# Hybrid decoder layer on eight cores: outputs and prefix tiles in front of the last state input

## The diff under test

TensorE's and ScalarE's order in the first block is changed: `state_in(0, 1, x)` comes ahead of the K matmuls (L521), the last state input of a pair (1, 1) comes behind the first output and tile of the pair before, and all six outputs of a pair have a tile behind them. Prefix tiles 4 and 5 are loaded into hTx slots 5 and 6 instead of 0 and 1; xw's second, third and fourth pair and the GLU weights wg have other halves in other places, and so other counts that they wait for. wg is loaded in two halves.

```diff
--- before.py
+++ after.py
@@ -191,14 +191,14 @@
             return [at(o, "%s_%d" % (name, i), [128, 8, 512], BF16) for i, o in enumerate(offsets)]
 
         xw = [halves("xw%d" % i, *o) for i, o in enumerate((
-            (base + 34816, mix_base + 27648), (base + 43008, base + 67584),
-            (base + 34816, base + 76800), (base + 43008, base + 67584)))]
+            (base + 34816, mix_base + 27648), (base + 67584, base + 43008),
+            (base + 34816, base + 51200), (base + 67584, base + 43008)))]
         XPAIR = [1, 2, 3, 0]
         wkv = [xw[3], halves("wkv1", base + 51200, base + 59392)]
         wqg = [halves("wqg0", base + 34816, base + 76800), halves("wqg1", base + 18432, base + 26624)]
         hTx = [at(o, "hTx%d" % i, [128, 16, 128], BF16) for i, o in enumerate(
             (base, base + 4096, base + 8704, base + 12800, mix_base + 23040, base + 43008, base + 47104))]
-        XSLOT = [(4, 5, 6, 4)[i] if i < 4 else i % 2 if i < 16 else i % 4 for i in range(32)]
+        XSLOT = [4 + i % 3 if i < 6 else i % 2 if i < 16 else i % 4 for i in range(32)]
         XUSE = [XSLOT[:i + 1].count(XSLOT[i]) for i in range(32)]
         s_kvw = [sem("wkv%d_in" % i) for i in range(2)]
         s_qgw = [sem("wqg%d_in" % i) for i in range(2)]
@@ -206,6 +206,10 @@
         s_xtab = [sem("xtab%d_in" % i) for i in range(3)]
         x_p, x_s, xa_k, xa_v, xa_R, xd_k, xd_c, xd_R = [sem("pre_" + x) for x in (
             "kv_proj", "state", "k_ev", "v_ev", "R_hi", "k_rot", "k_chain", "R_lo")]
+
+        def load_glu(g, half):
+            g.dma_start(out=wg[:, half * 4:half * 4 + 4], in_=w_glu[half * 512:half * 512 + 512, :].rearrange(
+                "(k p) c -> p k c", p=128)).then_inc(s_wg, 16)
 
         def load_half(g, w, done, hp, part, half):
             for x in range(2):
@@ -327,10 +331,10 @@
                     sp.wait_ge(s_hst[i], 16 * (3 if i < 5 else 2))
                 for n in range(32):
                     if n in (1, 2):
-                        sp.wait_ge(s_si, 8)
-                    elif n == 3:
-                        sp.wait_ge(x_p, 1)
-                    elif n in (4, 5):
+                        sp.wait_ge(s_si, 6 + n)
+                    elif n in (3, 4, 5):
+                        sp.wait_ge(x_p, n - 2)
+                    elif n in (6, 7):
                         sp.wait_ge(s_y, 6)
                     elif n in (18, 19):
                         sp.wait_ge(s_y, 12)
@@ -367,23 +371,25 @@
                 for i in range(6):
                     g.wait_ge(s_hst[i], 16 * (3 if i < 5 else 2))
                 load_half(g, xw[0], s_kvw[1], XPAIR[0], 0, 1)
-                g.wait_ge(s_si, 8)
-                g.wait_ge(x_p, 3)
+                g.wait_ge(s_y, 6)
                 load_half(g, xw[1], s_kvw[0], XPAIR[1], 0, 0)
-                g.wait_ge(s_y, 6)
+                g.wait_ge(x_p, 6)
                 load_half(g, xw[1], s_kvw[0], XPAIR[1], 0, 1)
                 g.wait_ge(x_p, 8)
                 load_half(g, xw[2], s_kvw[1], XPAIR[2], 0, 0)
-                g.wait_ge(s_y, 12)
+                g.wait_ge(s_si, 12)
                 load_half(g, xw[2], s_kvw[1], XPAIR[2], 0, 1)
                 g.wait_ge(x_p, 16)
                 for half in range(2):
                     load_half(g, xw[3], s_kvw[0], XPAIR[3], 0, half)
                 g.wait_ge(s_si, 16)
-                g.dma_start(out=wg[:], in_=w_glu.rearrange("(k p) c -> p k c", p=128)).then_inc(s_wg, 16)
+                load_glu(g, 1)
                 g.wait_ge(x_p, 24)
+                load_glu(g, 0)
+                g.wait_ge(s_y, 12)
                 for half in range(2):
                     load_half(g, wqg[0], s_qgw[0], 0, 1, half)
+
 
             @block.tensor
             def _(pe):
@@ -510,6 +516,8 @@
                 state_in(0, 0, 0)
                 state_in(0, 0, 1)
 
+                state_in(0, 1, 0)
+                state_in(0, 1, 1)
                 for ct in range(8):
                     pe.wait_ge(s_Cop, ct + 1)
                     if ct >= 2:
@@ -521,30 +529,25 @@
                             ins = pe.matmul(ps[4 + ct % 2][q * 32:(q + 1) * 32, 0:256], Bq[:, ct * 4 + q, r, :],
                                             Cop[:, ct * 4 + q, 0:8, r, :], start=(r == 0), stop=(r == 1))
                     ins.then_inc(s_k, 1)
-                state_in(0, 1, 0)
-                state_in(0, 1, 1)
-                for part in range(2):
-                    for x in range(2):
-                        state_in(1, part, x)
+                state_in(1, 0, 0)
+                state_in(1, 0, 1)
+                state_in(1, 1, 0)
                 for cp in range(4):
                     n = XFROM[cp]
-                    more = cp < 2
-                    if more:
-                        state_in(cp + 2, 0, 0)
-                    for g in range(4):
+                    for g in range(6):
+                        if g == 4 and cp < 2:
+                            state_in(cp + 2, 0, 1)
+                        if g == 5 and cp < 2:
+                            state_in(cp + 2, 1, 0)
                         out(cp, g)
                         if n + g < XFROM[cp + 1]:
                             pre_tile(n + g)
-                    if more:
-                        state_in(cp + 2, 0, 1)
-                    out(cp, 4)
-                    if more:
-                        state_in(cp + 2, 1, 0)
-                    out(cp, 5)
-                    for i in range(n + 4, XFROM[cp + 1]):
+                        if g == 0 and cp < 3:
+                            state_in(cp + 1, 1, 1)
+                        if g == 1 and cp < 2:
+                            state_in(cp + 2, 0, 0)
+                    for i in range(n + 6, XFROM[cp + 1]):
                         pre_tile(i)
-                    if more:
-                        state_in(cp + 2, 1, 1)
                 pre_state(31)
 
             @block.scalar
@@ -647,6 +650,8 @@
                     a.activation(out=f, in_=f, func=AF.Sin, scale=2 * math.pi).then_inc(s_abs, 1)
                     a.wait_ge(s_abs, 2 * i + 2)
                     a.activation(out=g, in_=g, func=AF.Sin, scale=-2 * math.pi, bias=small[:, 13:14]).then_inc(s_E, 1)
+                evict(0, 1, 0)
+                evict(0, 1, 1)
                 for ct in range(8):
                     a.wait_ge(s_k, ct + 1)
                     a.wait_ge(s_zero, 8 + ct // 4)
@@ -655,32 +660,27 @@
                                            in_=ps[4 + ct % 2][q * 32:(q + 1) * 32, 0:256].rearrange("p (n c) -> p n c", n=8),
                                            func=AF.Copy)
                     ins.then_inc(s_kev, 1)
-                evict(0, 1, 0)
-                evict(0, 1, 1)
                 a.wait_ge(s_frac, 4)
                 for ct in range(8):
                     a.activation(out=diag[:, ct, 0, :], in_=ident_f[:], func=AF.Copy, scale=dsm_t[:, ct:ct + 1]).then_inc(s_diag, 1)
                     a.activation(out=diag[:, ct, 1, :], in_=ident_f[:], func=AF.Copy, scale=dlo[:, ct:ct + 1]).then_inc(s_diag, 1)
-                for part in range(2):
-                    for x in range(2):
-                        evict(1, part, x)
+                evict(1, 0, 0)
+                evict(1, 0, 1)
                 for cp in range(4):
                     n = XFROM[cp]
-                    more = cp < 2
-                    for g in range(4):
+                    if cp < 3:
+                        evict(cp + 1, 1, 0)
+                    for g in range(6):
                         gelu(cp, g)
                         if n + g < XFROM[cp + 1]:
                             pre_evict(n + g)
-                    if more:
-                        evict(cp + 2, 0, 0)
-                        evict(cp + 2, 0, 1)
-                    gelu(cp, 4)
-                    gelu(cp, 5)
-                    for i in range(n + 4, XFROM[cp + 1]):
+                        if g == 0 and cp < 3:
+                            evict(cp + 1, 1, 1)
+                        if g == 3 and cp < 2:
+                            evict(cp + 2, 0, 0)
+                            evict(cp + 2, 0, 1)
+                    for i in range(n + 6, XFROM[cp + 1]):
                         pre_evict(i)
-                    if more:
-                        evict(cp + 2, 1, 0)
-                        evict(cp + 2, 1, 1)
                 pre_R(3)
 
             @block.vector
@@ -1083,7 +1083,7 @@
 
             @block.tensor
             def _(pe):
-                pe.wait_ge(s_wg, 16)
+                pe.wait_ge(s_wg, 32)
                 for n in range(24):
                     m, (t0, t1) = n // 3, TS[n % 3]
                     if n >= 2:
```

## What the kernel has to compute

```python
# one layer; u, q, k, v, g are column ranges of h @ w_in
bu = einsum('nlgh,gph->lngp', ug, b_bar);  bu[0] += lam_bar * x0
_, xs = associative_scan(lambda i, j: (a_j*a_i, a_j*b_i + b_j), (a, bu))   # S5 states
y = real(einsum('lngp,ghp->nlgh', xs, c)) + d * u
y = gelu(y);  y = y * sigmoid(y @ w_glu + b_glu)
# retention, chunk by chunk
r_new = r * chunk_decay + einsum('bhmd,bhme->bhde', rotary(k) * k_decay, v)
```

## Where the time went without the edit

| what | value |
|---|---|
| time before, median of 3 (lowest, highest) | 2043.78 us (2043.47, 2043.95) |
| the profiled execution's own time; its span | 2043.22 us; 2041.6 us |
| spans of the eight cores | 2024.1 to 2041.6 us |
| busy: PE, DVE, ACT, POOL | 1842.6, 846.1, 462.2, 295.3 us |
| L504, prefix tiles: x512, mean of one matmul | 121.0 us, 392 ns |
| L504: idle before | 17.2 us, DMA xw<-w_in 10.6 |
| L451, state inputs: x1024, busy; idle before | 26.8 us; 44.5 us, ACT wzs 28.5 |
| xw<-w_in, quarter of a pair's weights, issue to landing | 9.4 us |
| hTx<-hT_d, issue to landing | 5.2 us |

### Its profile

One profiled execution on the slowest core, in us unless ns is written; L12 is line 12 of the kernel. 1 busy time (PEld: TensorE's weight loads), 2 busy tenths in 40 slices (PEclk: granted clock), 3 DMA queues, 4 the chain that ended last, 5 costly groups with the idle time before them and its releaser, 6 DMA issues.

```text
span 2041.6 us, 32403 instructions; the slowest of 8 cores (2024.1 to 2041.6 us)
## 1 busy us (share of the span) xinstructions
PE 1842.6 (90%) x12056; PEld 1011.8 (50%) x12056; DVE 846.1 (41%) x1566; ACT 462.2 (23%) x1090; POOL 295.3 (14%) x296
## 2 busy tenths in 40 slices
PE   1789557798999999799999999999999999999997
PEld 0456433344545545345555554554555455545653
DVE  6478877774355555315342123112211321131127
ACT  3454532222344444204200000000000000000024
POOL 4001101010133332110101210220121012101100
PEclk9899669899999999899999999999999999999999
DMA  9753047495558448455559880985398269809604
GB/s 199 175 157 123 25 79 157 108 205 138 122 63 107 61 49 165 122 115 55 91 54 125 103 103 11 136 121 64 52 145 113 22 96 120 112 4 124 63 22 165
DMA packets 316522, 207.89 MB, mean 102 GB/s; under 512 B 219472, under 2 KB 287440, under 8 KB 312656
## 3 DMA queue, kind: packets, MB, share of 16 engines
q0 software_dynamic: 271440, 111.16, 46.9%
q1 hardware_dynamic: 44928, 94.65, 14.9%
HBM read 289.12 MB, written 27.82 MB: 155 GB/s over the span
## 4 chain that ended last, share of the span: by engine, by line
PE 57%; ACT 0%; issue 0%; DVE 0%; DVEq 0%; ACTq 0%
PE ps L1525 34%; PE ps L1549 17%; PE ps L1502 6%; PE ps L266 0%; PE ps L1538 0%; DVE actT L1590 0%; ACT sil L1640 0%; ACT sqs L1646 0%; DVEq L1447 0%; ACT mixT L298 0%; ACT small L1653 0%; DVE small L1613 0%; DVE small L1616 0%; DVEq L1589 0%; ACTq L1639 0%
## 5 line engine op out<-in xcount | busy, mean ns | idle before, releaser
L1525 PE MATMUL ps<-mixT,wgu 128*128 128x384 bf16 x4224 | 689.0, 326 | 1.5 <-ACT mixT L298 1.3
L1525 PEld LDWEIGHTS ps<-mixT,wgu 128*128 128x128 bf16 x4224 | 413.1, 98 | 275.9 <-issue 1.8
L1549 PE MATMUL ps<-w,actT 128*128 128x512 bf16 x1584 | 342.8, 379 | 9.6 <-DVE actT L1590 9.6
L1590 DVE TENSOR_TENSOR actT<-sil,ps 128x384 bf16<-128x384 f32 x132 | 73.2, 555 | 598.2 <-ACT sil L1640 598.2
L1559 DVE TENSOR_TENSOR xn<-xn,ps 128x512 f32<-128x512 f32 x252 | 171.9, 687 | 260.7 <-PE ps L1549 177.0
L1640 ACT ACTIVATE sil<-ps 128x384 f32<-128x384 f32 x132 | 64.8, 491 | 908.2 <-PE ps L1525 908.2
L1549 PEld LDWEIGHTS ps<-w,actT 128*128 128x128 bf16 x1584 | 154.5, 98 | 197.3 <-issue 11.8
L1476 POOL DMA_DIRECT2D wgu<-w_f x88 | 101.0, 1153 | 596.5 <-PE ps L1525 533.3
L411 PE MATMUL ps<-ring,wblk 128*128 128x384 bf16 (+1 forms) x768 | 127.2, 327 | 13.8 <-DMA wblk<-w_in 11.9
L504 PE MATMUL ps<-xw,hTx 128*128 128x512 bf16 x512 | 121.0, 392 | 17.2 <-DMA xw<-w_in 10.6
L1196 PE MATMUL ps<-wqg,hTo 128*128 128x512 bf16 x576 | 135.8, 379 | 0.0
(11 more groups left out here) (227 smaller groups left out, 1658.7 us busy)
## 6 DMA issues: line engine op xcount, KB each, us to landing
wgu<-w_f POOLq DMA_DIRECT2D x88, 512.0 KB, 9.2
w<-w_f POOLq DMA_DIRECT2D x11, 2048.0 KB, 17.1
xa<-xs SPq DMA_DIRECT2D x17, 1024.0 KB, 8.7
hTx<-hT_d SPq DMA_DIRECT2D x32, 512.0 KB, 5.2
xw<-w_in POOLq DMA_DIRECT2D x20, 512.0 KB, 9.4
xn<-xs SPq DMA_DIRECT2D x9, 1024.0 KB, 9.2
y<-yo SPq DMA_DIRECT2D x18, 512.0 KB, 2.7
hT_d<-ring SPq DMA_DIRECT2D x17, 512.0 KB, 8.4
```

Source lines behind the costliest of these rows:

```text
L1525: ins = pe.matmul(ps[pb + x][:, 0:cn], wgu[fc % 3][:, k, x, :], h2T[:, k, c0:c0 + cn], start=(k == 0), stop=(k == 15))
L1549: ins = pe.matmul(ps[4 + cb][:], actT[k][:, ri * 128:(ri + 1) * 128], w2[k // 4][:, k % 4, cb * 512:(cb + 1) * 512], start=(k == 0), stop= ...
L1590: v.tensor_tensor(out=actT[fi][:, c0:c0 + cn], in0=sil[n % 2][:], in1=ps[(n % 2) * 2 + 1][:, 0:cn], op=ALU.mult).then_inc(s_act, 1)
```

## A guess before measuring

No single engine was taken to set the pace between 222 and 501 us; TensorE's waits push the end. Start, slots, third pair and short waits make 32 us, less 6 us given back: 26 us, so 2018 us, range 2006 to 2031.

## Measured

The kernel now needs 1.0% less time.

| | before | after |
|---|---|---|
| median of 4 (lowest, highest) | 2043.87 us (2043.47, 2149.46) | 2026.97 us (2024.48, 2029.0) |
| profiled execution's time; span | 2043.22; 2041.6 us | 2027.57; 2026.0 us |
| mean span of the eight cores, profiled execution | 2034.8 us | 2018.0 us |
| busy: PE, DVE, ACT, POOL | 1842.6, 846.1, 462.2, 295.3 us | 1842.0, 846.0, 462.0, 296.3 us |

The ratio after to before is 0.9899, 95% interval 0.9852 to 0.9947; the two medians alone give 0.9917, well inside that interval.

The account below looks back on a forecast made before the run.

Parts of the forecast that it names:

- The bottleneck: Between 222 and 501 us no single engine sets the pace; every wait of TensorE there pushes the end.
- The start: Start of the stage: first output right behind Xb, 10 us, and VectorE's wait of 4.1 us gone; together 14 us.
- The spacing of the later state inputs: Short waits between state inputs, some 4 us in all, go as well.
- The waits on slots and the third pair: Ahead of tile 4 about 5 us go, 1 or 2 return at tile 6; third pair's second half: 10.6 us go whole.
- What was given back: At tile 8, a wait of 6 us for the second pair's halves, now issued two tiles before use.
- VectorE's room: VectorE waits 48.5 us for tiles now, so it has room to follow a faster TensorE.
- The other side: Late second pair stalls tile 8; VectorE's fixed order passes it to later outputs: about 2055 us; slower 0.05.

## Review

### Why the prediction was right in its direction and range and wrong in several of its terms

The forecast was 2018 us with 2006 to 2031; the kernel took 2026.97 us, 16.9 us less than before where 26 us less was forecast. The main cause of the gain is that TensorE no longer stands still in the recurrence stage for evictions, tiles and weights that other work can cover: in the mean of eight cores the stage went from 273.0 to 256.2 us, with 25.4 us less of waits for evictions of state inputs and K, 5.1 us less for transposed tiles and none of the 7.2 us for the third pair's weights, against 8.2 us of a new wait for Xb (the states that the outputs need), 10.0 us for the second pair's weights and 4.0 us more for VectorE. The parts are told below by the mean span of the eight cores, each against the kernel before on the same chip; they were measured on three sets of executions and carry an uncertainty of some us.

**The bottleneck was read rightly.** The prediction said that no engine alone sets the pace and each wait of TensorE in this stage pushes the end. With the third pair's second half alone put back in its old place, the stage from one pair's first output to the next one's took 12.5 us more, nothing of that was absorbed behind it, and the mean span was 9.8 us longer (the profiled stage compares two chips, the mean spans don't). With the K matmuls alone put back in front of the own inputs, VectorE's 4.1 us came back, the first output was 3.6 us later, and the mean span was 3.3 us longer.

**The start was mis-sized, the first term that failed.** The prediction took 10 us for the first output directly behind Xb and 4 us for VectorE's earlier start, 14 us together. The first output did come 13.5 us earlier, but that was not the gain. With the start alone moved in the kernel before, the stage was 5.4 us shorter and the mean span 9.8 us, not 14. The state inputs that stood between Xb and the first output were not removed but moved behind it, with a wait for an eviction still between them, and the outputs behind such waits ran at half clock (13.1 us of outputs between the first outputs of pairs 0 and 1, against 10.8). Only the standstill that the output and the tile now cover is a gain. The time of an event had been read; the sum needed the idle time of the engine.

**The spacing of the later state inputs was under-sized.** The prediction gave 4 us for short waits between them, without rows. With the last state inputs of pairs 2 and 3 alone put back in front of the outputs, the stage was 7.3 us longer and the mean span 6.0 us, with two waits of 2.5 us for ScalarE's evictions in it.

**The waits on slots and the third pair went as forecast.** Tile 4's wait for its slot went, with 0.9 us coming back at tiles 6 and 7 (6.8 to 0.9 us between the first outputs of pairs 0 and 1); the slots were not put back alone, so what this is worth at the end is argued from the waits. The third pair's wait went whole; it was put at 10.6 us from the slowest core, and its mean over eight cores was 7.2 us.

**What was given back was under-sized.** The prediction estimated 6 us at tile 8 for the second pair's late weights. It was 10.0 us in the mean and 6.1 to 14.3 us by core, and on the slowest core the tile then ran at half clock, 6.35 us against 3.62. The four quarters, issued from 315.07 to about 320 us there, took 12.3 to 23.2 us each (median 17.5), and the last landed at 343 us. The estimate had started from a median of 9.4 us over all such loads, and on the slowest core of the kernel before the same four, issued in two pairs 13 us apart, took a median of 8.4 us. With three quarters of these weights left out the wait vanished; the stage was 7.6 us shorter and the mean span 12.6 us. Issuing the third pair's load later did not help (mean wait 9.5 against 9.9 us on the same four cores), so it isn't mainly that load which stretches it. Whether it is the four in a row, the tile loads beside them or the later issue was not tried. The Trainium skill, in "DMA: Bandwidth & Descriptors" under "SWDGE vs HWDGE vs iDMA", says that only one queue is allocated for transfers issued from GpSimd; the trace of the kernel before agrees, as from 215 to 515 us all 12.58 MB of GpSimd's weight loads stand in one queue, and the tile loads in another.

**VectorE's room was not free.** The prediction took VectorE's 48.5 us of waits as room to follow. It followed on the whole, but TensorE's waits for its keys and Rlo (the low part of the retention state) rose from 5.2 to 9.3 us, 2.7 of the 4.0 us ahead of pair 1's first output. On one core VectorE has no wait longer than 0.3 us from 276 to 322 us and rotates tile 5's keys behind the last part of the next Xb; TensorE waits 3.05 us for them, and the tile behind takes 5.30 us where others take 3.62. So on this short stretch VectorE sets the pace, though the waits summed over the stage said that it had room. With the wait at tile 8 gone these waits were 9.8 us and with the wait at tile 16 back 7.9 us. Whether another place for the rotation in VectorE's order would remove them was not tried.

**The other side.** A stall at tile 8 that spreads through VectorE's fixed order was named as the way to a slower kernel. The stall is there, and it makes VectorE wait 15.9 us for that tile, but with the stall gone the pair's first output came 12.5 us earlier and the end 7.6 to 12.6 us, so it was not multiplied.

The misses are mostly to one side: the start was put 4.2 us too high, what was given back 6.6 us too low, and VectorE at nothing where it took 4.0 us; the spacing, 2 us too low, made up for a little. So it is the width of the range, 13 us above the forecast, that held, and not the sum. With 9.8 us for the start, 5.1 for the slots, 7.2 for the third pair, 6.0 for the spacing and 12.6 given back, the parts make 15.5 us, against 16.8 measured. They need not add up, as each was taken beside another order.

### What to carry to other kernels

When work is moved behind an event, the event's earlier time is not the gain: count the engine's standstill that the order before had and the new one covers, and charge the moved work and its remaining waits after the event. A buffer freed early for one load is freed late for another, so for each load compare the issue's count with the first use in the new order, and estimate its landing from loads that were issued as many at a time, not from the median over all of them (17.5 against 9.4 us here). Where an eviction stands between two matmul groups on the same banks, an output and a tile placed between them take the wait away (2.5 us each here). Room that an engine has over a stage is not room at each place in it.

### What the runs showed of the hardware

- Four transfers of 512 KB issued within 5 us took 12.3 to 23.2 us each, 28 us from the first issue to the last landing, while the DMA share stood between 1.09 and 1.39; the eight cores differed by more than a factor of two in the wait that this left (6.1 to 14.3 us).
- The clock was 0.50 (1.2 GHz) after TensorE had stood still, and a tile's 16 matmuls took 6.35 us instead of 3.62 us. The Trainium skill, in "TensorE: Matmul & The Clock Gate", Part 1, calls the throttled state the default that activity releases; the trace agrees, with 0.50 from 344 to 348 us and 0.92 from 348 to 352 us, TensorE being busy in both.
- It also fell behind a shorter wait, of 1.82 us: with the start alone moved, the clock was 0.57 in the 4 us behind a stretch in which TensorE was busy 2.18 of 4 us, and the output there took 3.4 us instead of 1.9.
